# A different weighting and split of the mixer steps beside the expert gathers

## What was changed

`weight_of` is multiplied by a factor by kind of step: 1.6 for the logits, turns and value products of attention (`lg`, `tp`, `vl`), 0.85 for the merge (`mg`), the output projection (`out`), the query projection (`qy`) and the first projections (`z`, `viw`). A step with more weight gets more gathers beside it. The shares of the side list change from 0.7 for period 0 and 1.0 for periods 1 to 5 to 0.35, 1.15 and then 1.0. No step is added or removed, and the order within the side list stays.

```diff
-SPARE_PE, SPARE_DVE, SHARE_0 = 2.0, 1.6, 0.7
+SPARE_PE, SPARE_DVE = 2.0, 1.6
+
+CHAIN = {"lg": 1.6, "tp": 1.6, "vl": 1.6, "mg": 0.85, "out": 0.85, "qy": 0.85, "z": 0.85, "viw": 0.85}
+
+SHARES = [0.35, 1.15, 1.0, 1.0, 1.0, 1.0]
...
     pe, dve = load_of(s)
-    return max(pe / SPARE_PE, dve / SPARE_DVE, 0.01)
+    return CHAIN.get(s[0], 1.0) * max(pe / SPARE_PE, dve / SPARE_DVE, 0.01)
...
-    shares = [SHARE_0] + [1.0] * (SETS[last][0] - 1)
+    shares = SHARES
     beside_of = parts(side, shares) + [pick(t) for t in SETS[last][1:]] + [[], []]
```

## What the kernel has to compute

```python
aq, ak, av, iq, ik, iw, gq, gk, gv, glog, gr, ga, gb = mixer_inputs(h, pos, w_in, w_fa, b_fa)
o_a = sparse_attention(...)     # top-256 keys by an indexer score, then softmax over them
o_b = gla(...)                  # gated linear attention, chunk by chunk
m   = sigmoid(ga) * (o_a @ w_pa) + sigmoid(gb) * (norm(o_b) * silu(gr) @ w_pb)
h1  = LN1(alpha * h + m @ w_out)

q = (h1 @ w_pq)                               # 8 heads, two halves each
v1, i1 = top_k(q_first @ pk1, 16);  v2, i2 = top_k(q_second @ pk2, 16)
sc, j = top_k(v1 + v2, 16)                    # 16 of 16384 experts per head
e = experts of j;  g = softmax(sc)
a = gelu(einsum('nhkd,nd->nhk', pu[e], h1))   # 128 gathered rows of 1024 per token
y = LN2(alpha * h1 + einsum('nhk,nhkd->nd', g * a, pv[e]))
```

## Where the time went without the edit

| what | before |
|---|---|
| median of the timed runs | 4224.35 us |
| profiled execution, its span | 4229.13 us, 4227.3 us |
| PE busy | 2624.5 us (62%) |
| DVE busy | 2565.5 us (61%) |
| GpSimd (POOL) busy | 2434.2 us (58%) |
| moved by DMA | 1327.20 MB, mean 314 GB/s |
| software queue (the gathers and the packing of weights) | 1145.73 MB |
| chain that ended last | PE 35%, DVE 24%, POOL 16%, DMA 14%, issue 9% |

### Profiler output for the unedited kernel

The page is one execution under the profiler, slowest core; times in us unless marked ns, Lnnn a source line. Parts: engine busy times, 40 slices in busy tenths (PEclk is TensorE's granted clock), DMA queues, the critical chain, the costliest instruction groups (busy, mean ns, idle before and its releaser), DMA issues.

```text
span 4227.3 us, 37978 instructions
## 1 busy us (share of the span) xinstructions
PE 2624.5 (62%) x12614; PEld 1582.6 (37%) x12614; DVE 2565.5 (61%) x5983; ACT 502.4 (12%) x1153; POOL 2434.2 (58%) x2187
## 2 busy tenths in 40 slices
PE   8898165598838668888276657798752323233444
PEld 6687144357505334666043334457420000000000
DVE  2214879944796996447949998344796555555211
ACT  2311011220101112201011112210100000000000
POOL 0011344445676665456756766366676777777774
PEclk8698576689958676899676777689875555555665
DMA  6286576789988997799888998599988999999997
GB/s 189 90 270 210 190 238 227 283 292 396 392 322 336 348 364 275 273 403 391 312 308 303 360 332 297 205 343 383 362 338 320 365 352 381 349 356 374 382 371 277
DMA packets 455263, 1327.20 MB, mean 314 GB/s; under 512 B 60304, under 2 KB 144720, under 8 KB 455072
## 3 DMA queue, kind: packets, MB, share of 16 engines
q0 software_dynamic: 314352, 1145.73, 73.0%
q1 hardware_dynamic: 140720, 179.06, 12.4%
HBM read 1280.13 MB, written 44.49 MB: 313 GB/s over the span
## 4 chain that ended last, share of the span: by engine, by line
PE 35%; DVE 24%; POOL 16%; DMA 14%; issue 9%; ACT 2%; SPq 0%; DVEq 0%; POOLq 0%; ACTq 0%
PE ring L842 14%; POOL v_rows L811 9%; DMA v_rows<-in_pv,expert_by_token 9%; PE acc L1078 8%; DVE u_rows L1739 7%; POOL u_rows L801 6%; PE ring L978 4%; PE ring L848 3%; DVE stage L1553 3%; DVE m L1551 2%; DMA u_rows<-in_pu,expert 2%; DMA w_blocks<-packed_weights 2%; PE turns L998 2%; PE ring L988 1%; DVE one_hot L1717 1%
## 5 line engine op out<-in xcount | busy, mean ns | idle before, releaser
L801 POOL DMA_INDIRECT u_rows<-in_pu,expert x1056 | 1225.8, 1161 | 1015.4 <-DVE dots L1739 720.9
L1739 DVE CUSTOM_DVE_ANT_0 u_rows<-u_rows,h 128x1024 f32<-128x1024 f32 x1056 | 1267.5, 1221 | 590.8 <-DMA u_rows<-in_pu,expert 574.9
L1078 PE MATMUL acc<-v_rows,columns 128*32 128x512 f32 x4224 | 810.1, 906 | 985.8 <-DMA v_rows<-in_pv,expert_by_token 980.7
L811 POOL DMA_INDIRECT v_rows<-in_pv,expert_by_token x1056 | 1170.3, 1108 | 360.8 <-issue 297.6
L842 PE MATMUL ring<-xT_sb,w_blocks 128*128 128x256 f32 (+1 forms) x3296 | 828.0, 410 | 66.5 <-DMA w_blocks<-packed_weights 32.2
L842 PEld LDWEIGHTS ring<-xT_sb,w_blocks 128*128 128x128 f32 x3296 | 658.5, 203 | 239.8 <-issue 87.8
L1078 PEld LDWEIGHTS acc<-v_rows,columns 128*32 128x32 f32 x4224 | 160.0, 143 | 1490.9 <-issue 1480.4
L817 POOL DMA_DIRECT2D packed_weights<-w_blocks x71 | 37.9, 534 | 397.9 <-DMA w_blocks<-in_w_in 196.0
L1551 DVE MAX8 m<-stage 128x8 f32<-128x384 f32 (+6 forms) x209 | 182.9, 875 | 1.3
L1553 DVE MATCH_REPLACE8 stage<-m,stage 128x384 f32<-128x384 f32 (+6 forms) x209 | 180.0, 861 | 0.0
L1598 DVE TENSOR_TENSOR stage<-stage,ring 128x256 f32<-128x256 f32 (+1 forms) x64 | 27.4, 429 | 249.6 <-PE ring L842 249.6
(11 more groups left out here) (199 smaller groups left out, 2638.2 us busy)
## 6 DMA issues: line engine op xcount, KB each, us to landing
w_blocks<-packed_weights SPq DMA_DIRECT2D x162, 512.0 KB, 6.8
packed_weights<-w_blocks POOLq DMA_DIRECT2D x54, 512.0 KB, 4.8
w_blocks<-packed_weights SPq DMA_DIRECT2D x48, 576.0 KB, 7.0
w_blocks<-in_w_in SPq DMA_DIRECT2D x40, 512.0 KB, 5.2
u_rows<-in_pu,expert POOLq DMA_INDIRECT x1056, 6.5
v_rows<-in_pv,expert_by_token POOLq DMA_INDIRECT x1056, 6.5
packed_weights<-w_blocks POOLq DMA_DIRECT2D x16, 576.0 KB, 4.4
w_blocks<-in_w_pq SPq DMA_DIRECT2D x16, 512.0 KB, 3.8
```

The costliest lines, as they stand in the source:

```text
L801: pool.indirect_dma_start(out=U[:, n % RU, :], out_offset=None, in_=io["pu"], in_offset=bass.IndirectOffsetOnAxis(ap=expert[:, t % 3, k:k ...
L811: pool.indirect_dma_start(out=VR[:, n % RV, :], out_offset=None, in_=io["pv"], in_offset=bass.IndirectOffsetOnAxis(ap=eT[:, t % 4, tk:tk + ...
L1078: last = pe.matmul(acc[TS * c:TS * (c + 1), half * 512:(half + 1) * 512], cols[:, x, c, a:a + TS], VR[:, n % RV, half * 512:(half + 1) * 5 ...
L1739: dve.tensor_tensor_reduce(U[:, n % RU, :], U[:, n % RU, :], h1[:, home(t), :], 1.0, 0.0, ALU.mult, ALU.add, dots[:, t % 2, k:k + 1]).then ...
```

## On the chip

Faster: a run takes 0.79% less time than it did.

The changed kernel takes 4199.24 us (median of five runs, 4183.44 to 4204.38), beside 4230.67 us for the kernel before on the same chip: a ratio of 0.9921, 95% interval 0.9896 to 0.9947. That is faster by 31 us between the medians and by about 33 us by the ratio, where 80 us had been forecast. The profiled execution, of 4183.44 us, is the fastest of the five, so its stretches are read here for their proportions and not for the total.

What follows compares the result with a forecast made beforehand. The bound was taken to change by stage: DVE late in period 0, DMA and PE in queries, nothing full in the last group's attention. 4224 - 40 (split) - 40 (factors) = about 4145 us, 8 times in 10 between 4075 and 4230.

Steps and rivals of the forecast that it cites:

- The 40 us of the split: Periods 0 and 1: period 0, DVE-bound, shorter by 90 us, 50 us given back in period 1, net 40 us gained.
- The 40 us of the factors: Three groups: some 85 gathers moved out of full stages, at 1.3 us each 115 us at most, a third credited: 40 us.
- Attention was taken to be free: Attention, last group: nothing full (DMA 0.59, DVE 40 of 106 us), so about 20 more gathers go into idle time.
- a third of 1.3 us for each gather: Stages the gathers leave: 0.52 MB at 396 GB/s is 1.3 us each; only a third credited, PE being near its limit.
- The way to the other side: PE-bound merge and queries don't shorten, DMA idles, period 1 lengthens more than period 0 gains: about 4255 us; slower: 0.16.

## Afterwards

### Why the forecast had the side right and the size wrong

The forecast was 4145 us, 80 us less than before: 40 us from the smaller share of side work in the first period, and 40 us from moving gathers out of merge and queries into attention. Measured were 33 us. The main cause of the measured gain is the factor 1.6 on attention's steps: alone it took 4173.41 us beside 4228.27 us (ratio 0.9868, 0.9848 to 0.9887). The new split of the side list brings nothing (alone 4228.66 us beside 4223.68 us, ratio 1.001, 0.9997 to 1.0022). The factors 0.85 (on the merge, the output and query projections and the first projections) take away some of the gain when they stand beside the 1.6: both with the old split took 4198.0 us (ratio 0.9929, 0.9913 to 0.9946). With the new split the medians say the same (4180.18 us, ratio 0.9881, 0.9856 to 0.9905, without the 0.85; 0.9921, 0.9896 to 0.9947, for the whole change), though those intervals overlap a little.

Stages are named here as follows, each summed over groups 1 to 3: the linear steps with key selection (from the first gate of the linear attention to the first logits), attention (to the first merge), merge and queries (to the next pick). Their times are from one trace for each kernel.

**The 40 us of the split: this step failed.** The forecast said that period 0 gets shorter by 90 us and that 50 us come back in period 1. The first half was right: with the split alone the period ended at 725.2 us instead of 822.6 us. The error was to take the length of a period as a cost. All engines run one list, and the split only moves gathers along it. With the split alone, from the first dot product to the attention of group 1, 63 more gathers were issued (213 for 150), of which 31 are `pu` rows with a dot product on DVE. DVE was the fullest engine there (341 of 380 us busy before), so these were paid: 31 dot products at 1.22 us and 0.08 us for reading the sum are 40 us by DVE's rows, and the stretch grew by 33.6 us. The attention, merge, queries and picks of group 1, relieved of 53 gathers, gave back 23.3 us. The trace with the split had its first dot product 8.2 us earlier, which no edit explains; even so the attention of group 2 began at 1622.4 us, for 1619.1 before. The idle DMA time of period 0 was hardly a reserve, since a gather of `pu` rows there needs DVE, which had little time left.

**The price of the dot product holds.** It stood in the rows at 1218 ns for 1024 columns. The Trainium skill, page "VectorE: DVE Perf Modes", section "The TRN2 errata", gives (N+151)/0.96 ns for a float32 `tensor_tensor` add of N columns, checked there at 512 and 2048 columns; for 1024 columns that would be an estimate of 1224 ns. The trace agrees (1218 ns), for a multiplication with a sum.

**The 40 us of the factors: the sum came near (about 30 us), its terms did not.** The number of gathers moved was right: the forecast said some 85, and the traces have 66 more in attention with the whole change (265 for 199) and 83 with both factors and the old split. (85 gathers at its 1.3 us are 111 us, not 115, which changes little.) Three terms were off.

- Attention was taken to be free. It is cheap, but not free: 71 gathers more cost 19.0 us over three groups with attention's factor alone, 0.27 us each, at a granted clock that was higher there (0.83, 0.77 and 0.69 in the three groups, for 0.74, 0.67 and 0.68).
- Merge and queries were credited with a third of 1.3 us for each gather taken out, because PE was near its limit beside a full DMA. On average that came out: with both factors 60 gathers fewer saved 26.2 us, 0.44 us each. But it is one price for two stages with different limits. The row that the forecast took for the queries (951 to 1056 us) is the merge and the output projection. In the merge PE is full (286 of 290 us), and there 12 to 20 gathers fewer saved next to nothing in the three pairs of traces that differ by the 0.85 (1.0 us less, 1.0 more, 1.4 less); with a weight of 0.2 on merge and queries it was 28.5 us for 108 gathers, 0.26 us each. In the queries PE was busy 263 of 353 us and DMA full in groups 1 and 2 (1.01 and 1.02), and there 22 gathers fewer, with attention's factor alone, saved 18.4 us, 0.84 us each. The 0.85 takes its gathers out of the merge, and hardly any (2 to 8) out of the queries.
- Where else gathers would come from was left out. A greater weight in one place thins all others. With attention's factor alone, 25 gathers fewer in the linear steps, where DVE is busy 760 of 815 us, came with 30.8 us less, half of them (15 us) in DVE's own busy time; with a weight of 0.2 on merge and queries, 171 more gathers in the linear steps cost 168.8 us, 0.99 us each. The 0.85 undid more than half of the gain: with both factors 14 of the 25 were back in the linear steps, for 19.1 us. With the new split, adding the 0.85 put 10 more there, for 12.5 us.

**The way to the other side** that the forecast named, merge and queries bound by PE and DMA idle in them, holds for the merge and not for the queries, and it is what the 0.85 ran into. It did not turn the result, because attention's factor gained more.

**What stays open.** The 0.85 alone took 4207.74 us (ratio 0.9947, 0.993 to 0.9964), about 20 us less than before, while beside the 1.6 with the old split it costs about 25 us. Why the gains don't add up (55 and 20 us alone, 26 to 30 us together) is not shown: the trace with the 0.85 alone is of an execution 26 us above its median, and in it merge and queries took 858.2 us, for 859.1 before. Why the linear steps with attention's factor got shorter by twice what DVE saved is open too, and whether the split costs a few us cannot be told apart from nothing.

### What to carry to other kernels

When two kinds of work are threaded into one list, price a unit of the moved work in each stage by the engine that is full there, and sum what is paid where it arrives against what is saved where it leaves; the length of a period or an idle share of another engine is not a gain. Cut the stages finely enough that each has one such engine: here merge and queries looked like one stage, but gathers taken out of the merge, where PE was full, saved next to nothing, and gathers taken out of the queries, where DMA was full, 0.84 us each. Raising the weight of the one stage with room (attention) draws from all the others in proportion, and that was better here than choosing by hand where to draw from: 55 us against 26 to 30 us with the factors 0.85 beside it.

### What was not expected

The tail from the end of period 5 on, the same steps in every kernel, took 1033.3 us in the profiled execution of the kernel before and 1015.9 us in that of the changed one, so 17 us of the difference between these two traces belong to no edit. With attention's factor alone, timed at 55 us less, the tail took 1033.3 us again; over the eight traces it ran from 1015.9 to 1037.2 us. The stretch ahead of the first dot product, also the same steps everywhere, ran from 455.2 to 464.6 us, longest in the kernel before. So a difference of under half a per cent was read here from timed runs, and from traces only where it stood in the stretch that the edit touches; a stage that differs by a few us between two single traces shows nothing by itself.
